# A decoder layer on one core: x fetched in column strips, the first weight half taken block by block, small loads moved back

**Profiler page.** One profiled execution on the slowest core, in us unless ns is written; L12 is line 12 of the kernel. 1 busy time (PEld: TensorE's weight loads), 2 busy tenths in 40 slices (PEclk: granted clock), 3 DMA queues, 4 the chain that ended last, 5 costly groups with the idle time before them and its releaser, 6 DMA issues.

```text
span 341.5 us, 4485 instructions
## 1 busy us (share of the span) xinstructions
PE 332.1 (97%) x1591; PEld 272.0 (80%) x1591; DVE 214.9 (63%) x303; ACT 184.0 (54%) x258; POOL 21.5 (6%) x33
## 2 busy tenths in 40 slices
PE   6999989999999999999999999999999999999994
PEld 3778868887688888888888888888888888888883
DVE  2787999576675479766546564565455645656863
ACT  3795945577346647645444454354534543634841
POOL 4032510000800000000000000000000000000000
PEclk9999999999999999999999999999999999999998
DMA  7797658743424453576655455556555655650002
GB/s 260 228 393 252 186 160 259 239 144 117 131 61 156 152 146 137 194 224 202 198 181 189 163 204 187 171 192 198 182 184 167 205 185 169 197 167 21 2 32 91
DMA packets 27326, 59.13 MB, mean 173 GB/s; under 512 B 3448, under 2 KB 4528, under 8 KB 27312
## 3 DMA queue, kind: packets, MB, share of 16 engines
q1 hardware_dynamic: 27296, 58.93, 52.8%
q10 hardware_dynamic: 16, 0.00, 0.0%
HBM read 57.88 MB, written 1.05 MB: 173 GB/s over the span
## 4 chain that ended last, share of the span: by engine, by line
PE 89%; DVE 5%; ACT 3%; DMA 2%; issue 1%; SPq 0%; DVEq 0%; ACTq 0%
PE ps L942 25%; PE ps L946 25%; PE ps L943 25%; PE ps L964 3%; PE ps L1199 2%; DMA w_raw<-in_w_in 2%; DVE w_lo L546 1%; ACT w_hi L300 1%; PE ps L970 1%; PE ps L1124 1%; PE ps L1129 1%; PE ps L1253 1%; PE ps L1252 1%; PE ps L1251 1%; PE ps L1072 1%
## 5 line engine op out<-in xcount | busy, mean ns | idle before, releaser
L826 DVE TENSOR_TENSOR w_lo<-w_raw,w_hi 128x1024 fp32r<-128x1024 f32 x56 | 68.5, 1226 | 68.0 <-ACT w_hi L499 67.9
L499 ACT ACTIVATE w_hi<-w_raw 128x1024 fp32r<-128x1024 f32 x56 | 59.2, 1060 | 77.4 <-PE ps L946 76.6
L942 PE MATMUL ps<-w_hi,act_hi 128*128 128x512 f32 x232 | 92.6, 399 | 1.5 <-DVE w_lo L546 1.5
L946 PE MATMUL ps<-w_hi,act_lo 128*128 128x512 f32 x232 | 90.6, 390 | 0.0
L943 PE MATMUL ps<-w_lo,act_hi 128*128 128x512 f32 x232 | 90.4, 389 | 0.0
L546 DVE TENSOR_TENSOR w_lo<-w_raw,w_hi 128x1024 fp32r<-128x1024 f32 x50 | 61.3, 1236 | 29.6 <-ACT w_hi L300 29.2
L300 ACT ACTIVATE w_hi<-w_raw 128x1024 fp32r<-128x1024 f32 x50 | 52.6, 1059 | 35.9 <-PE ps L946 33.1
L942 PE MATMUL ps<-w_hi,mix_hi 128*128 128x512 f32 x160 | 62.5, 391 | 0.0
L943 PE MATMUL ps<-w_lo,mix_hi 128*128 128x512 f32 x160 | 62.3, 389 | 0.0
L942 PEld LDWEIGHTS ps<-w_hi,act_hi 128*128 128x128 f32 x232 | 43.6, 188 | 11.2 <-DVE w_lo L546 1.8
L946 PEld LDWEIGHTS ps<-w_hi,act_lo 128*128 128x128 f32 x232 | 43.6, 188 | 9.3
(11 more groups left out here) (216 smaller groups left out, 278.6 us busy)
## 6 DMA issues: line engine op xcount, KB each, us to landing
w_raw<-in_w_up SPq DMA_DIRECT2D x32, 512.0 KB, 3.7
w_raw<-in_w_down SPq DMA_DIRECT2D x32, 512.0 KB, 3.2
w_raw<-in_w_in SPq DMA_DIRECT2D x24, 512.0 KB, 5.7
w_raw<-in_w_out SPq DMA_DIRECT2D x8, 512.0 KB, 3.4
w_raw<-in_w_ple_gate SPq DMA_DIRECT2D x8, 512.0 KB, 3.8
h<-in_x SPq DMA_DIRECT2D x2, 512.0 KB, 4.0
w_raw<-in_w_ple_proj SPq DMA_DIRECT2D x2, 512.0 KB, 5.6
out<-z SPq DMA_DIRECT2D x3, 256.0 KB, 2.0
```

Source lines behind the costliest of these rows:

```text
L499: nc.scalar.activation(w_hi[:, v % PAIRS, :], w_raw[:, v % RAW, :], ACT.Copy).then_inc(hi_done, 1)
L826: nc.vector.tensor_tensor(w_lo[:, v % PAIRS, :], w_raw[:, v % RAW, :], w_hi[:, v % PAIRS, :].bitcast(F32), ALU.subtract).then_inc(lo_done, 1)
L942: nc.tensor.matmul(ps[:, bank(t, n), :], sh, wh[:, k, w], start=first and k == 0, stop=False)
L946: mm = nc.tensor.matmul(ps[:, bank(t, n), :], sl, wh[:, k, w], start=False, stop=last and k == kn - 1)
```

**Old kernel.**

| | before |
|---|---|
| time, median of 3 runs | 343.35 us (343.15 to 343.45) |
| the profiled execution | span 341.5 us |
| PE busy | 332.1 us, 97% |
| DVE, ACT, POOL busy | 63%, 54%, 6% |
| 0 to 9.2 us: PE busy, DMA share, rate | 5.88 us, 81%, 262 GB/s |
| 9.2 to 20 us: PE busy, DMA share, rate | 10.80 of 10.80 us, 82%, 270 GB/s |
| 20 to 32 us: PE busy, DMA share, rate | 12.00 of 12.00 us, 97%, 345 GB/s |
| 32 to 46 us: PE busy, DMA share, rate | 12.47 of 14.00 us, 43%, 128 GB/s |
| 46 to 60 us and 60 to 330 us: PE busy | 14.00 of 14.00 us and 270.00 of 270.00 us |
| granted TensorE clock, each stretch up to 330 us | 1.00 |
| x, two transfers of 512 KB | 4.0 us from issue to landing, median |
| `w_in`, transfers of 512 KB | 5.7 us from issue to landing, median |

**Computes.**

```python
u   = RMSNorm(h)                      # (256, 1024)
z   = u @ W_in                        # GLA {q,k,v,gate,low-rank gate}, MoBA {q,k,v}
h  += concat(GLA heads, MoBA heads) @ W_out
h  += sqrelu(RMSNorm(h) @ W_up) @ W_down
h  += sigmoid(RMSNorm(h) @ W_pg) * RMSNorm(p[i] @ W_pp)
```

**Modification.** x comes in four strips of 256 columns (two row blocks of the transposed x each). Strip 0 is followed by the two blocks of weight half 0 as transfers of their own, then strips 1 to 3, each followed by the weight half that it meets; all small loads come behind weight half 3. Half 0 is cast, split and multiplied one block of 128 rows at a time, in the order in which its parts come; the transposes of strips 1, 2 and 3 stand between the products of halves 0, 1 and 2. Half 2 is now multiplied part by part too. ScalarE and VectorE take half 2 before strip 2. The first block of x transposed goes to PSUM bank 2 instead of bank 4. The nine warm-up matmuls become three before the transpose of the gains, two before strip 0 and one behind it.

```diff
--- before.py
+++ after.py
@@ -43,7 +43,9 @@
 LOWRANK = 16
 TAU = 16.0
 EPS = 1e-6
-WARM_UP = 9
+WARM_UP = (3, 2, 1)
+STRIP = 256
+STRIPS = D // STRIP
 HALF = 1024
 RAW, PAIRS = 8, 4
 C_GQK, C_GV, C_GG, C_GA, C_MQ, C_MK, C_MV = 0, 512, 1024, 1536, 1552, 2064, 2576
@@ -75,6 +77,11 @@
 GATE_PIECES = [(0, 0, 0, NW), (0, 1, 0, NW), (1, 0, 0, NW), (1, 1, 0, NW // 2), (1, 1, NW // 2, NW)]
 
 T_BANK = [4, 4, 0]
+
+
+def strip_place(i, kt):
+    return (2, 0) if (i, kt) == (0, 1) else (T_BANK[i] + kt // 2, kt % 2)
+
 
 
 def build(nc, x, p, positions, g_mix, w_in, w_a2, b_a, g_gla, g_mq, g_mk, w_out, g_ffn, w_up, w_down,
@@ -178,13 +185,16 @@
 
         raw_ready = [sem(f"raw_ready{i}") for i in range(RAW)]
         hi_done, lo_done, half_used = sem("hi_done"), sem("lo_done"), sem("half_used")
-        x_in = [sem(f"x_in{t}") for t in range(T)]
+        x_in = [sem(f"x_in{b}") for b in range(STRIPS)]
         ga_in, p_in, a2_in, mix_in, rows_in, pos_in, inv_in, b_in, bc_in, ple_in = (
             sem(n) for n in ("ga_in", "p_in", "a2_in", "mix_in", "rows_in", "pos_in", "inv_in", "b_in", "bc_in", "ple_in"))
         ident_ready, zeros_ready, ones_ready, consts = sem("ident_ready"), sem("zeros_ready"), sem("ones_ready"), sem("consts")
         gains_T, gains_ready = sem("gains_T"), sem("gains_ready")
+        first_x_T = sem("first_x_T")
         x_T, act_hi_ready, act_lo_ready = sem("x_T"), sem("act_hi_ready"), sem("act_lo_ready")
         p_T, p_hi_ready, p_lo_ready = sem("p_T"), sem("p_hi_ready"), sem("p_lo_ready")
+        first_raw, first_act_hi, first_act_lo, first_w_hi, first_w_lo = (
+            sem(n) for n in ("first_raw", "first_act_hi", "first_act_lo", "first_w_hi", "first_w_lo"))
         ss_ready, ms_ready, rough_ready, rs_ready = sem("ss_ready"), sem("ms_ready"), sem("rough_ready"), sem("rs_ready")
         ga_zeros, ga_hi_ready, ga_lo_ready, ga_done, ga_copied, apre_done = (
             sem(n) for n in ("ga_zeros", "ga_hi_ready", "ga_lo_ready", "ga_done", "ga_copied", "apre_done"))
@@ -256,17 +266,28 @@
                     nc.sync.dma_start(g_mk_b[:, :], g_mk.partition_broadcast(P)).then_inc(bc_in, 16)
                     nc.sync.dma_start(g_gla_b[:, :], g_gla.partition_broadcast(P)).then_inc(bc_in, 16)
 
-            for t in range(T):
-                nc.sync.dma_start(h[:, t, :], x[t * P:(t + 1) * P, :]).then_inc(x_in[t], 16)
+            def load_strip(b):
+                c = slice(b * STRIP, (b + 1) * STRIP)
+                nc.sync.dma_start(h[:, :, c], x[:, c].rearrange("(t p) n -> p t n", p=P)).then_inc(x_in[b], 16)
+
+            load_strip(0)
+            first = cols_half(w_in, 0, GROUP_COLS[0])
+            nc.sync.dma_start(raw_slot(0, 2)[:, 0, :], first[:, 0, :]).then_inc(first_raw, 16)
+            nc.sync.dma_start(raw_slot(0, 2)[:, 1, :], first[:, 1, :]).then_inc(raw_ready[0], 16)
+            for b in range(1, STRIPS):
+                load_strip(b)
+                load(b, cols_half(w_in, 2 * b, GROUP_COLS[0]))
+            for j in range(4):
+                small_loads(j)
             for i, n0 in enumerate(GROUP_COLS):
+                if i == 0:
+                    continue
                 if i == 5:
                     nc.sync.dma_start(g_ple_b[:, :], g_ple.partition_broadcast(P)).then_inc(ple_in, 16)
                     for n in range(2):
                         load(H_PP + n, cols_half(w_pp, 0, n * NW))
                 for j in range(4):
                     load(H_GROUP[i] + j, cols_half(w_in, 2 * j, n0))
-                    if i == 0:
-                        small_loads(j)
             for k in range(KT):
                 load(H_OUT + k, rows_half(w_out, k * P))
             for j in range(4):
@@ -323,23 +344,32 @@
 
             def high_transposed(i, b):
 
-                act.wait_ge(x_T, 4 * i + b + 1)
+                if (i, b) == (0, 0):
+                    act.wait_ge(first_x_T, 1)
+                else:
+                    act.wait_ge(x_T, 4 * i + b + 1)
                 for k in range(2):
+                    if (i, b, k) == (0, 0, 1):
+                        act.wait_ge(x_T, 1)
                     c = KT * i + 2 * b + k
-                    last = nc.scalar.activation(act_hi[:, 2 * b + k, :], ps[:, T_BANK[i] + b, k * SEQ:(k + 1) * SEQ], ACT.Copy,
+                    bank, m = strip_place(i, 2 * b + k)
+                    last = nc.scalar.activation(act_hi[:, 2 * b + k, :], ps[:, bank, m * SEQ:(m + 1) * SEQ], ACT.Copy,
                                                 scale=gains[:, c:c + 1])
+                    if (i, b, k) == (0, 0, 0):
+                        last.then_inc(first_act_hi, 1)
                 last.then_inc(act_hi_ready, 1)
 
             nc.scalar.dma_start(mix_rows[:, :], g_mix.rearrange("(k p) -> k p", p=P)).then_inc(mix_in, 16)
             nc.scalar.preload_act_table(ACT.Sin)
             act.wait_ge(gains_ready, 1)
             high_transposed(0, 0)
-            split(0)
+            act.wait_ge(raw_ready[0], 16)
+            nc.scalar.activation(w_hi[:, 0, NW:], w_raw[:, 0, NW:], ACT.Copy).then_inc(hi_done, 1)
             high_transposed(0, 1)
             split(1)
+            split(2)
             high_transposed(0, 2)
             high_transposed(0, 3)
-            split(2)
             act.wait_ge(ga_in, 16)
             act.wait_ge(ga_zeros, 1)
             nc.scalar.activation(ga_pack[:, :, 0:LOWRANK], w_ga[:, :, :], ACT.Copy).then_inc(ga_hi_ready, 1)
@@ -573,12 +603,28 @@
                         act_hi[:, 2 * b + k, :].bitcast(F32), ALU.mult, ALU.subtract)
                 last.then_inc(act_lo_ready, 1)
 
-            low_transposed(0, 0)
-            split(0)
+            def first_low(k):
+                bank, m = strip_place(0, k)
+                return nc.vector.scalar_tensor_tensor(
+                    act_lo[:, k, :], ps[:, bank, m * SEQ:(m + 1) * SEQ], gains[:, k:k + 1],
+                    act_hi[:, k, :].bitcast(F32), ALU.mult, ALU.subtract)
+
+            dve.wait_ge(first_raw, 16)
+            nc.vector.tensor_copy(w_hi[:, 0, 0:NW], w_raw[:, 0, 0:NW]).then_inc(first_w_hi, 1)
+            dve.wait_ge(first_act_hi, 1)
+            first_low(0).then_inc(first_act_lo, 1)
+            dve.wait_ge(first_w_hi, 1)
+            nc.vector.tensor_tensor(w_lo[:, 0, 0:NW], w_raw[:, 0, 0:NW], w_hi[:, 0, 0:NW].bitcast(F32),
+                                    ALU.subtract).then_inc(first_w_lo, 1)
+            dve.wait_ge(act_hi_ready, 1)
+            first_low(1).then_inc(act_lo_ready, 1)
+            dve.wait_ge(hi_done, 1)
+            nc.vector.tensor_tensor(w_lo[:, 0, NW:], w_raw[:, 0, NW:], w_hi[:, 0, NW:].bitcast(F32),
+                                    ALU.subtract).then_inc(lo_done, 1)
             low_transposed(0, 1)
             split(1)
+            split(2)
             low_transposed(0, 2)
-            split(2)
             low_transposed(0, 3)
             dve.wait_ge(ga_hi_ready, 1)
             nc.vector.tensor_tensor(ga_pack[:, :, LOWRANK:2 * LOWRANK], w_ga[:, :, :], ga_pack[:, :, 0:LOWRANK].bitcast(F32),
@@ -948,10 +994,12 @@
                             mm.then_inc(cols_done, 1)
                 mm.then_inc(half_used, 1)
 
-            def first_product(v, i, bank, j=0):
+            def first_product(v, i, bank, j=0, then=None):
 
                 wh, wl = halfmat(w_hi, v, 2), halfmat(w_lo, v, 2)
                 for a, w, start in ((act_hi, wh, True), (act_lo, wh, False), (act_hi, wl, False)):
+                    if then and a is act_lo:
+                        then()
                     if a is act_lo:
                         pe.wait_ge(act_lo_ready, 4 * i + j + 1)
                     elif w is wl:
@@ -966,22 +1014,50 @@
                 mm.then_inc(half_used, 1)
 
             def transpose(i, kt, t):
-                b, c = kt // 2, (kt % 2 * T + t) * P
-                return nc.tensor.transpose(ps[:, T_BANK[i] + b, c:c + P], h[:, t, kt * P:(kt + 1) * P], ident[:, :])
+                bank, m = strip_place(i, kt)
+                c = (m * T + t) * P
+                return nc.tensor.transpose(ps[:, bank, c:c + P], h[:, t, kt * P:(kt + 1) * P], ident[:, :])
+
+            def warm_up(n):
+                for _ in range(n):
+                    nc.tensor.matmul(ps[:, 7, :], zeros[:, 0:P], zeros[:, :], start=True, stop=True)
+
+            def strip_transposes(b):
+                pe.wait_ge(x_in[b], 16)
+                for k in range(2):
+                    for t in range(T):
+                        mm = transpose(0, 2 * b + k, t)
+                    if k == 1 or b == 0:
+                        mm.then_inc(first_x_T if k == 0 else x_T, 1)
+
+            def first_terms(k, a, w, start):
+                for t in range(T):
+                    mm = nc.tensor.matmul(ps[:, t, :], a[:, k, t * P:(t + 1) * P], halfmat(w, 0, 2)[:, k, :], start=start, stop=False)
+                return mm
 
             pe.wait_ge(zeros_ready, 1)
-            for _ in range(WARM_UP):
```

(32 more changed lines are left out.)

**Effect.** About level: a run takes 0.25% more time than it did.

| | before | after |
|---|---|---|
| time, median of 20 runs each | 342.92 us (342.15 to 343.45) | 343.68 us (343.11 to 344.37) |
| ratio to before, 95% interval | | 1.0025 [1.0018, 1.0032] |
| span of the profiled execution | 341.5 us | 341.8 us |

The changed kernel is slower by 0.25%, 0.8 us by the medians. Single executions of either kernel scatter over more than a microsecond, so the two profiled spans, 0.3 us apart, are one draw each.

A forecast was written before the change was run, and what follows sets the result against it. The prediction took TensorE to set the end: a first product 4.1 us earlier, less 1.5 for transposes and 0.9 for waits, leaves 1.7 us, so 341.6 us against 342.92 before, range 340.4 to 342.9.

The forecast's parts named there:

- the first product starts 4.1 us earlier: Start of TensorE's products: strip 0 and first weight block are 512 KB instead of 1.5 MB, first product at 5.1 us, not 9.20.
- transposes and waits give back 2.4 us: Between TensorE's first products: moved transposes take 1.5 us, waits for strip, cast and low part 0.9 us.
- the chain starts from the gate products, so it moves along: Behind the low-rank gate products: VectorE's and ScalarE's chain starts from them, so it moves with their 1.7 us lead.
- who reads the small loads: In the load queue: the small loads land later, but their readers follow some us behind; no size given.
- the lead at the gate products: At the low-rank gate products on TensorE: they start 4.1 - 1.5 - 0.9 = 1.7 us earlier.
- twelve transposes: Twelve of TensorE's 16 transposes of x move in between the products, 0.121 us each, costing 1.5 us.
- The waits and slow products: Between TensorE's blocks: waits for strip, cast and low part cost 0.9 us; the 24 products keep their 5.68 us.
- the broken warm-up: First 24 products stay at 0.42 us: 4.4 us added, some 1.6 in waits, time 344.5 us; slower given 0.05.
- The wait of 1.5 us for a weight's low part: Behind the gate products: the one wait left in the chain, 1.5 us, stays as it is.
- TensorE is full from 46 us on: From 46 us on TensorE is full, so the 1.7 us lead reaches the end.
- TensorE's work ahead of the gates reaches the end: From its first product at 9.20 us TensorE runs almost without a gap and sets the end.

**Why the prediction was wrong.**

The forecast was 341.6 us, 1.7 us faster. It said that the first product starts 4.1 us earlier, that transposes and waits give back 2.4 us, and that the rest reaches the end because the chain behind starts from TensorE's gate products.

**The main cause.** The changed kernel is slower (343.68 against 342.92 us, ratio 1.0025 [1.0018, 1.0032]) because weight half 4, the first 512 KB of the second column group, lands too late. With this one transfer moved ahead of all small loads but the first (the gate weights) the time was 342.85 us, 0.9997 [0.9987, 1.0006] of the time before: the whole loss gone. With one more half of 512 KB put ahead of it, it was 345.16 us. In the changed kernel's trace the engines' own path to the cast of half 4 ends 0.88 us ahead of the landing. Still, five products on zeros ahead of the gate products cost that kernel another 0.6 us (344.3 us), and 0.7 us with half 4 early (343.57 us). So in most executions this path must end closer to the landing than in that trace, or reach the end in another way; the runs do not tell which.

Half 4's place makes 0.8 us of the 2.5 us between the forecast gain of 1.7 us and the measured loss of 0.8. The rest is a lead that was not there: with half 4 early the change is worth 0.07 us (342.92 against 342.85 us) where 1.7 was forecast.

**The step that failed: "the chain starts from the gate products, so it moves along".** It starts from ScalarE's cast of half 4, which needs two things, ScalarE done with its work on the gates and p, and half 4 in SBUF. Before, half 4 had landed at 19.7 us and the first decided, at 20.64; the margin was 0.9 us. All fourteen small loads stood ahead of half 4 already; the change put three more transfers there (two strips more, one half in two), 23 issues instead of 20, and moved the small loads into one row, in which one issue was held up for 2.1 us. Half 4 was issued at 14.28 us instead of 12.37 and landed at 20.8 us. The count of issues alone does not make it late: with the small loads back in their old places the same 23 were through at 12.26 us, and then another half was late. The prediction looked at who reads the small loads, and not at what stands behind them in the queue. The trace of before gave what was needed: the issue of half 4, its landing, and the cast.

How firmly that cast sets the end, the eight traces show:

| kernel | cast of half 4 starts, us | the waiting product starts, us | span, us |
|---|---|---|---|
| before | 20.64 | 45.16 | 341.5 |
| before, three products on zeros | 20.63 | 45.14 | 341.5 |
| changed | 20.91 | 45.43 | 341.8 |
| changed, five products on zeros | 21.21 | 45.71 | 342.0 |
| changed, small loads back in their places | 21.23 | 45.71 | 342.0 |
| changed, half 5 ahead of half 4 | 22.95 | 47.44 | 343.8 |
| changed, half 4 ahead of the small loads | 20.66 | 45.14 | 341.5 |
| the same, five products on zeros | 20.49 | 44.98 | 341.2 |

The product follows the cast by 24.48 to 24.52 us in all eight, and the end follows the product by 296.2 to 296.4 us.

The other event, ScalarE being done, had changed too. Before, ScalarE waited 0.54 us for the gate products (until 19.71 us). After, it worked without a wait from the pickup of x's last strip (14.74 us) to the end of the cast of p (20.03 us); the cast of p started 4.65 to 4.69 us behind that pickup in all four traces of the changed order without zero products. The pickup needs the transposes of that strip, which the change put in among the products of half 2 (14.10 us), while before all transposes were done by 7.74 us. So an earlier start of the gate products could shorten ScalarE's path by that wait and little more: in the changed kernel's trace the cast of p starts 0.72 us earlier (19.43 against 20.15 us). This is read from the traces, not tried by a run.

**Behind a row of small loads the queue falls short of bytes.** In the changed kernel's trace the fourteen small loads were issued one after the other from 6.17 to 14.24 us, about 0.45 us each, one held up for 2.1 us. Over this stretch the DMA engines were still 97% busy at 302 GB/s, which makes 2.4 MB, while the small loads are 0.7 MB: they worked on what had been queued before. Towards its end they ran short: 70% busy from 12 to 14 us, 22% at 60 GB/s from 14 to 16 (60% and 148 GB/s before), 43% from 16 to 18 (90% before). The section "What DMA-bound means" in the Trainium skill's page "Perfetto Trace Analysis" names the issuing engine as a limit of its own, when its track is solid with DMA slices, which are descriptor generation and not data movement. From 12 us on the trace agrees. The section "Issuing engines are not separate DMA queues" of the Trainium skill's page "DMA: Bandwidth & Descriptors" calls the time of initiating a DMA usually small beside the DMA itself. For a single small load the trace agrees (about 0.45 us of issue, 2.8 to 6.9 us from issue to landing); but the issues follow one another, and fourteen of them, 0.7 MB together, took 8.1 us. Putting the small loads back between the halves did not help (343.76 us): then half 2 came late, and ScalarE waited 2.28 us for it.

**The mis-sized term: the lead at the gate products, forecast 1.7 us.** The two profiled executions show 0.8 us (17.62 to 16.83). Even that is not typical: with half 4 early the changed kernel's gate products started at 17.61 us, and the kernel before with three zero products ahead of its gates started its first product at 8.39 us instead of 9.20, and the zero products, in the place of the gates, at 16.95. In these four traces either order's gates fall between 16.8 and 17.6 us, and with half 4 out of the way the changed kernel is as fast as before, so the lead is worth nothing that the runs can measure.

Where it went can be read in the changed kernel's trace. The first product did start early (5.51 us, forecast 5.1), but from there to the gate products it took 11.32 us, against 8.42 before: 1.07 us for twelve transposes (forecast 1.5); 0.85 us because the first four products took 1.84 us instead of 0.99; 0.41 us in the rest of half 0; 0.11 us in half 1; 0.46 us in half 2 and before the gates. The waits and slow products come to 1.8 us, where 0.9 was forecast.

The slow products were named as a risk ("the broken warm-up"), rightly in kind and too large in size: four products of 24 ran at that pace. From 6.07 to 7.35 us they start 0.42 to 0.43 us apart, and from 8.03 us on 0.22 to 0.24. For 512 columns 0.43 us is the 1.2 GHz level and 0.23 us close to the 2.4 GHz level. The granted clock of the records is 1.00 in both stretches, so it does not show the difference. Before, the engine had run nine warm-up products and sixteen transposes ahead of its first product; after, five of them, then four transposes and one more, with gaps. The Trainium skill's page "TensorE: Matmul & The Clock Gate", section "Wait — 56ns, not 53.3ns?", gives 426.7 and 215.7 ns from start to start at 512 columns for the two levels; the trace's 0.43 us agrees with the first, and its 0.23 us lies a little above the second. That the changed warm-up causes it was read from the trace, not tried by a run.

**What held.** The wait of 1.5 us for a weight's low part stayed, at 1.5 to 1.7 us in all eight traces, and its end moves with the cast, from which its chain starts. That TensorE is full from 46 us on held: the end followed that product by the same 296 us in all traces. And that TensorE's work ahead of the gates reaches the end was true of the kernel before: three products on zeros there cost 0.64 us (1.0020 [1.0011, 1.0029]).

**What to carry to other kernels.**

When loads are put in another order in one queue, list for every load, also for those that did not move in the program, its issue, landing and first use; the first load behind the reordered ones is the one to look at, even if nothing waits for it now. A row of small loads takes time in the queue for its issues though it moves few bytes (here 8.1 us for fourteen loads of 0.7 MB together), and ahead of a large transfer it can leave the DMA engines short of work (here 22% busy from 14 to 16 us). And where a chain starts at the later of two events with a margin under a microsecond, gaining on one of them is worth at most that margin; if the gain delays the other, it is lost.

**What was not expected of the hardware.**

The landing of the first transfer differs between executions: in the changed order x's first strip, issued at 0.82 us in all six traces, landed 2.8 us later in one and 3.1 to 3.7 us later in the five others. TensorE's transposes of it started at 3.69 us in the one and at 4.07 to 4.56 in the others, and those of the last strip at 14.10 us and 14.14 to 15.45 (the latest with half 2 late as well). Two traces of different kernels that differ by less than that cannot tell a lead of some tenths of a microsecond.
